# The second scan's inverse: two heads stacked in one product, column growth kept in 64 by 64 blocks

## The chip, the cores and the metric

The kernel runs on one core of a Trainium2 chip. The core's engines work side by side, each on its own stream of instructions, and wait for each other through semaphores: TensorE (PE) multiplies matrices, VectorE (DVE) and ScalarE (ACT) work on elements, GpSimd (POOL) too, and SyncE (SP) issues DMAs here. PE's array of 128 by 128 can be used as tiles: weights of 64 by 64 fill one of four quadrants, 64x128 (rows by columns) a row tile, 128x64 a column tile. The metric is the device time of one execution, in microseconds (us).

## The reference, cut to what matters

Two transformer blocks run one after the other. The change lies in the second, in the recurrence of its first branch (8 heads of 64 values, 1024 tokens):

```python
def rwkv7_scan(r, w, k, v, a_vec, b_vec):
    ...
    def step(state, inp):
        r_t, w_t, k_t, v_t, a_t, b_t = inp
        sa = jnp.einsum('bhvk,bhk->bhv', state, a_t)
        state = (state * w_t[:, :, None, :] + sa[..., None] * b_t[:, :, None, :]
                 + v_t[..., None] * k_t[:, :, None, :])
        y_t = jnp.einsum('bhvk,bhk->bhv', state, r_t)
        return state, y_t
```

Behind it stand a group norm over each head, a bonus, a gate and an output product; the other branch is an attention, and the two are merged:

```python
        br_a = (y_a * jax.nn.silu(z_a)) @ w_pa[l]
        br_b = (y_b * jax.nn.silu(z_b)) @ w_pb[l]
        merged = jax.nn.sigmoid(g_a) * br_a + jax.nn.sigmoid(g_b) * br_b
```

## The kernel before

`rwkv_scan` does the recurrence in 16 chunks of 64 tokens, two chunks (`par` 0 and 1) to a pair, so eight pairs `i`. Within a chunk the steps become products of matrices and the inverse of a unit lower triangular 64 by 64 matrix, one for each head. Heads are kept in four pairs `p` (RP = 4), `hh` is the head in the pair; so a pair of chunks has 16 inverses, and the two of one `hh` and `p` fill 128 partitions.

The inverse is grown in levels. `first_level` (L3264) and `first_inverse` (L3618) make blocks of 2 by 2. Each level `l` from 1 to 5 (LAST) doubles the blocks in three steps:
- Row products, `rows_of_level`, `y1_product` (L3270): the off-diagonal part of the matrix by the inverse so far, into a PSUM bank; DVE masks it (`mask_level`, L3624) into the buffer `y1s[l]`.
- Row growth, `q0_product` (L3276): the new lower blocks of the inverse, added by DVE (`grow_rows`, L3631). The last level has none.
- Column growth, `q1_product` (L3282): the same for the transposed inverse, added by `grow_cols` (L3637). This is what `apply_inverse` (L3368) uses.

All of these are 64x64 weights with 32 streamed columns, 16 of each for a level. The order on PE is written out by hand. Half of the column growth is put, one by one, between the row growth of the second heads (`hh` = 1), the other half between the row products of the next level:

```python
                for p, par in groups:
                    last = y1_product(i, l, 1, p, par)
                    if l > 1:
                        before = q1_product(i, l - 1, 1, p, par)
```

Between the levels stand, as fillers while DVE masks and adds, the steps of the next pair (`chunk_products`, L3236; `turn_values`, L3244; `turn_keys`, L3253; `first_level`) and the recurrent steps of the pair before (`values_through`, L3339; `read_state`, L3353; `apply_inverse`; `use_u`, L3376 to L3389).

In the last pair there is no next one, and four tiles of the attention's output product (`attention_tile`, L3082 to L3084, three matmuls each) stand there instead; four more stand between the last steps of the recurrence. `finish_outputs` does the rest of the attention's product, the branch's own product and the merge. Its gates (`GB_AT`) are loaded during the scan by SP. POOL clears the `y1s` buffers (L3476 to L3480), which must be zero where the mask doesn't write.

Of the kernel before, what the change touches and what calls it, by code (L numbers as in the profile page):

```python
# [16 lines left out]
P = 128  # L17
# [61 lines left out]
def constant_tile():  # L79
# [16 lines left out]
    for n in range(LEVELS):  # L96
        b = 1 << n
        lev.append(((il // b) % 2 == 1) & (t // b == il // b - 1))
# [2995 lines left out]
def rwkv_scan(nc, m):  # L3094
# [19 lines left out]
    mats_s = [w[:, 2048 * b + 2048:2048 * b + 4096].rearrange("p (d h a x) -> p d h a x", d=2, h=2, a=RP) for b in range(3)]  # L3114
# [3 lines left out]
    y1s = [None, m.xtra[:, 0:512], m.xtra[:, 512:1024], m.xtra[:, 1024:1536], t[:, 1024:1536], t[:, 3328:3840]]  # L3118
# [3 lines left out]
    COLS_BANK, U_BANK = 7, 4  # L3122
# [5 lines left out]
    def heads(ap):  # L3128
        return ap.rearrange("p (b a c) -> p b a c", a=RP, b=2)

    def hx(ap, p, hh):
        return heads(ap)[:, hh, p, :]
# [32 lines left out]
    def products_bank(n, par):  # L3165

        return 2 * (n % 2) if n else 2 + 2 * par

    def keys_bank(n):
        return 2 * (n % 2) if n else 6  # L3170
# [8 lines left out]
    def half_cell(p, at=0):  # L3179
        return slice(at + 32 * p, at + 32 * p + 32)  # L3180

    def rows_bank(i, hh):

        return 2 * (i % 2) + hh

    def q1_place(i, l, hh):

        return (COLS_BANK, 128 * hh) if l < LAST else (rows_bank(i, hh), 128)

    def rows_count(i, l, hh):  # L3190
        return 2 * ((LAST - 1) * i + l - 1) + hh + 1

    def cols_count(i, l, hh):
        return 2 * (LAST * i + l - 1) + hh + 1
# [7 lines left out]
    gb_loaded, attn_gated, attn_hi, attn_lo = S("gb_loaded"), S("attn_gated"), S("attn_hi"), S("attn_lo")  # L3202

    with nc.Block() as block:
        @block.sync
        def _(sp):
            for k in range(4):
                sp.wait_ge(mats_masked, 2 * k + 1)
                load_projected(sp, m, 13 + 4 + k, Z_AT + k, z_loaded[k])
            for k in range(4):  # L3210
                sp.wait_ge(mats_masked, 4 * k + 2)
                load_projected(sp, m, 21 + KT + k, GB_AT[k], gb_loaded)
            sp.wait_ge(attn_gated, 4)
            for k in range(4, KT):
# [7 lines left out]
            sp.wait_ge(gb_loaded, 16 * KT)  # L3222

        @block.tensor
        def _(pe):
            def chunk_products(n, par):
                if n and par:
                    pe.wait_ge(mats_masked, 4 * n + 2)
                elif n > 1:
                    pe.wait_ge(cols_grown, cols_count(n - 2, LAST, 1))  # L3230
                elif n:
                    pe.wait_ge(tok_copied, 4)
# [8 lines left out]
            def turn_values(n):  # L3241
                pe.wait_ge(mats_masked, 4 * n + 4)
                for p in range(RP):
                    last = nc.tensor.matmul(m.ps[:, rows_bank(n, 0), p * P:(p + 1) * P], m.chunk(RV + p, slice(n * P, (n + 1) * P)),  # L3244
# [12 lines left out]
            def first_level(n):  # L3257
# [3 lines left out]
                for p, par in groups:  # L3261
                    for hh in range(2):
                        o = tile64(par ^ hh)
                        last = nc.tensor.matmul(m.ps[tile64(par), rows_bank(n, hh), cell(p)], hx(x0, p, hh)[o], eye[o],  # L3264
                                                start=True, stop=True)
                last.then_inc(y1, 2)

            def y1_product(i, l, hh, p, par):
                r = tile64(par)
                return nc.tensor.matmul(m.ps[tile64(par ^ hh), rows_bank(i, hh), half_cell(p)],  # L3270
                                        mats_s[i % 3][r, par, hh, p, 64:128], blocks(hx(inv[i % 2], p, hh)[r], l, 0),
                                        start=True, stop=True)

            def q0_product(i, l, hh, p, par):
                o = tile64(par ^ hh)
                return nc.tensor.matmul(m.ps[tile64(par), rows_bank(i, hh), half_cell(p)], hx(invt[i % 2], p, hh)[o],  # L3276
                                        blocks(hx(y1s[l], p, hh)[o], l, 0), start=True, stop=True)

            def q1_product(i, l, hh, p, par):
                o = tile64(par ^ hh)  # L3280
                bank, at = q1_place(i, l, hh)
                return nc.tensor.matmul(m.ps[o, bank, half_cell(p, at)], hx(y1s[l], p, hh)[o],  # L3282
                                        blocks(hx(invt[i % 2], p, hh)[o], l, 1), start=True, stop=True)

            def rows_of_level(i, l):
                if l == 1:
                    pe.wait_ge(first_rows, 2 * i + 1)
                else:
                    pe.wait_ge(rows_grown, rows_count(i, l - 1, 0))
                for p, par in groups:  # L3290
                    last = y1_product(i, l, 0, p, par)
                last.then_inc(y1, 1)
                if l == 1:
                    pe.wait_ge(first_rows, 2 * i + 2)
                else:
                    pe.wait_ge(rows_grown, rows_count(i, l - 1, 1))
                    pe.wait_ge(cols_grown, cols_count(i, l - 1, 0))
                for p, par in groups:
# [3 lines left out]
                last.then_inc(y1, 1)  # L3302
                if l > 1:
                    before.then_inc(q1, 1)

            def growth_of_level(i, l):
                n = 2 * (LAST * i + l - 1)
                pe.wait_ge(y1_masked, n + 1)
                if l == 1:
                    pe.wait_ge(invt_ready, i + 1)  # L3310
                if l == LAST:
                    for hh in range(2):
                        if hh:
                            pe.wait_ge(y1_masked, n + 2)
                        pe.wait_ge(cols_grown, cols_count(i, l - 1, hh))
                        for p, par in groups:
                            last = q1_product(i, l, hh, p, par)
                        last.then_inc(q1, 1)
                    return
                for p, par in groups:  # L3320
                    last = q0_product(i, l, 0, p, par)
                last.then_inc(q0, 1)
                pe.wait_ge(y1_masked, n + 2)
                if l > 1:
                    pe.wait_ge(cols_grown, cols_count(i, l - 1, 1))
                for p, par in groups:
                    last = q0_product(i, l, 1, p, par)
                    other = q1_product(i, l, 0, p, par)
                last.then_inc(q0, 1)
                other.then_inc(q1, 1)  # L3330

            def values_through(c):
# [4 lines left out]
                for p in range(RP):  # L3337
                    for hh in range(2):
                        last = nc.tensor.matmul(m.ps[tile64(par ^ hh), U_BANK + 1, second_cell(p)],  # L3339
# [901 lines left out]
```

## Time and profile before

| what | value |
|---|---|
| time, median of 3 runs | 2393.38 us (2393.06 to 2396.27) |
| profiled execution, its own time | 2392.46 us |
| its span | 2390.4 us, mean granted clock of PE 0.995 |
| PE busy | 2336.9 us (98%), 15904 matmul records |
| DVE busy | 1633.0 us (68%) |
| ACT busy | 1011.6 us (42%) |
| POOL busy | 741.2 us (31%) |

The span is what the trace covers; the device time of the same execution is some 2 us more. Busy means that the engine has an instruction under way: matmuls overlap in the pipeline, so a PE that is busy for 98% need not be at its peak. L12 is line 12 of the kernel.

### The profile page before, as it was taken

The page shows a single profiled execution, that of the slowest core. Times are in us where ns is not written, and L with a number is a line of the kernel's source. Part 1 is how long each engine was busy: PE and PEld are TensorE (multiplying, and loading weights), DVE is VectorE, ACT ScalarE, POOL GpSimd, SP SyncE. Part 2 cuts the span into 40 slices and gives each one's busy share as a digit, 9 for nine tenths or more (in the row PEclk, how much of TensorE's full clock was granted, in tenths as well). Part 3 has the DMA queues.
Part 4 walks back from the last instruction along what each step waited for, and adds up shares of the span by engine and source line. Part 5 has one row for each costly group of instructions (what it writes and reads, how often), then busy time and mean ns, then how long its engine had stood idle before and what let it go on. Part 6 is the DMA issues. An engine that isn't in the chain of part 4 may idle for free. (4 is left out here: it accounts for less than half of the span.)

```text
span 2390.4 us, 40016 instructions
## 1 busy us (share of the span) xinstructions
PE 2336.9 (98%) x15904; PEld 1886.0 (79%) x15904; DVE 1633.0 (68%) x2642; ACT 1011.6 (42%) x1704; POOL 741.2 (31%) x400
## 2 busy tenths in 40 slices
PE   9999999999999999999999899999999998999998
PEld 6888888887888888888877558787787667987787
DVE  5113652289789787898685499999997764556742
ACT  5205553364344343455543365445433663223332
POOL 2222424410000000005573216456362302231874
PEclk9999999999999999999999999999999999999999
DMA  4112312154642735403234204242244302012523
GB/s 153 45 46 100 130 45 108 52 220 176 264 172 76 286 115 214 178 36 106 71 116 161 69 20 135 73 132 95 94 145 104 79 19 66 28 48 75 209 80 115
DMA packets 116280, 266.15 MB, mean 111 GB/s; under 512 B 34648, under 2 KB 48384, under 8 KB 108928
## 3 DMA queue, kind: packets, MB, share of 16 engines
q1 hardware_dynamic: 109184, 251.01, 30.8%
q10 hardware_dynamic: 6912, 12.59, 1.5%
q8 instruction: 127, 2.08, 0.4%
q14 instruction: 57, 0.47, 0.1%
HBM read 214.59 MB, written 50.02 MB: 111 GB/s over the span
## 5 line engine op out<-in xcount | busy, mean ns | idle before, releaser
L336 PE MATMUL ps<-region_rounded,weights_hi_by_slot 128*128 128x512 f32 x1264 | 501.4, 397 | 2.4 <-DVE region_rounded L2323 2.1
L338 PE MATMUL ps<-region_rounded,weights_lo_in_place 128*128 128x512 f32 x1264 | 492.4, 390 | 0.0
L337 PE MATMUL ps<-region_rounded,weights_hi_by_slot 128*128 128x512 f32 x1264 | 491.9, 389 | 0.0
L330 POOL TENSOR_TENSOR weights_lo_in_place<-wbuf,weights_hi_by_slot 128x1024 fp32r<-128x1024 f32 x127 | 313.9, 2474 | 453.8 <-ACT weights_hi_by_slot L323 424.9
L336 PEld LDWEIGHTS ps<-region_rounded,weights_hi_by_slot 128*128 128x128 f32 x1264 | 237.3, 188 | 62.5 <-issue 8.3
L337 PEld LDWEIGHTS ps<-region_rounded,weights_hi_by_slot 128*128 128x128 f32 x1264 | 237.4, 188 | 50.9 <-issue 3.3
L338 PEld LDWEIGHTS ps<-region_rounded,weights_lo_in_place 128*128 128x128 f32 x1264 | 237.3, 188 | 50.0
L323 ACT CAST weights_hi_by_slot<-wbuf 128x1024 fp32r<-128x1024 f32 x129 | 133.9, 1044 | 146.1 <-DMA wbuf<-w_o 47.7
L1935 POOL TENSOR_TENSOR tmp<-tmp 128x512 f32<-128x512 f32 x14 | 21.4, 1530 | 541.2 <-ACT tmp L1742 540.8
L1498 PE MATMUL ps<-region_rounded,weights_hi_by_slot 128*128 128x512 f32 x448 | 175.1, 391 | 2.9 <-DVE mod L2162 2.0
L2792 DVE MAX8 gcols<-region 128x8 f32<-128x384 f32 (+5 forms) x192 | 171.6, 894 | 6.6
L1498 PE MATMUL ps<-region_rounded 128*128 128x512 f32 x448 | 175.0, 391 | 1.1 <-DVE region_rounded L2035 1.1
L1500 PE MATMUL ps<-region_rounded 128*128 128x512 f32 x448 | 174.4, 389 | 0.0
L1499 PE MATMUL ps<-region_rounded,weights_hi_by_slot 128*128 128x512 f32 x448 | 174.3, 389 | 0.0
L1500 PE MATMUL ps<-region_rounded,weights_hi_by_slot 128*128 128x512 f32 x448 | 174.3, 389 | 0.0
L1499 PE MATMUL ps<-region_rounded 128*128 128x512 f32 x448 | 174.3, 389 | 0.0
L2794 DVE MATCH_REPLACE8 region<-gcols,region 128x384 f32<-128x384 f32 (+5 forms) x192 | 168.2, 876 | 0.0
L728 DVE TENSOR_TENSOR region<-ps,xtra 128x512 f32<-128x512 f32 x32 | 21.8, 689 | 126.2 <-PE ps L338 126.2
L2107 DVE TENSOR_TENSOR region<-ps,region 128x512 f32<-128x512 f32 x112 | 77.0, 688 | 42.6 <-PE ps L1500 42.6
L1498 PEld LDWEIGHTS ps<-region_rounded,weights_hi_by_slot 128*128 128x128 f32 x448 | 84.1, 188 | 22.4 <-DVE mod L2162 3.3
L2035 DVE TENSOR_TENSOR region_rounded<-region,region_rounded 128x512 fp32r<-128x512 f32 x140 | 99.1, 710 | 0.8 <-PE ps L1500 0.8
L1498 PEld LDWEIGHTS ps<-region_rounded 128*128 128x128 f32 x448 | 84.1, 188 | 19.4 <-DVE region_rounded L2035 2.1
(447 smaller groups left out, 4807.7 us busy)
## 6 DMA issues: line engine op xcount, KB each, us to landing
region_rounded<-scratch_mlp_lo SPq DMA_DIRECT2D x21, 1024.0 KB, 4.9
region_rounded<-scratch_mlp_hi SPq DMA_DIRECT2D x21, 1024.0 KB, 6.9
wbuf<-w_hn SPq DMA_DIRECT2D x37, 512.0 KB, 4.0
wbuf<-w_mlp SPq DMA_DIRECT2D x32, 512.0 KB, 5.8
region<-w_mlp SPq DMA_DIRECT2D x32, 512.0 KB, 6.9
region<-xT SPq DMA_DIRECT2D x24, 512.0 KB, 5.7
wbuf<-w_in SPq DMA_DIRECT2D x24, 512.0 KB, 3.5
xtra<-w_ada SPq DMA_DIRECT2D x48, 256.0 KB, 3.0
```

Source lines behind the costliest of these rows:

```text
L323: self.nc.scalar.copy(self.hi_tile(n), self.m.raw4[:, n % SLOTS, :]).then_inc(self.hi_ready, 1)
L330: self.nc.gpsimd.tensor_tensor(self.m.lo4[:, n % SLOTS, :], self.m.raw4[:, n % SLOTS, :], self.hi_tile(n).bitcast(F32), ALU.subtract).then ...
L336: nc.tensor.matmul(out, m.hi4[:, s, w], m.rounded(hi + k, half(hf)), start=(k == 0), stop=False)
L337: nc.tensor.matmul(out, m.hi4[:, s, w], m.rounded(lo + k, half(hf)), start=False, stop=False)
L338: return nc.tensor.matmul(out, m.lo4[:, s, w], m.rounded(hi + k, half(hf)), start=False, stop=(k == KT - 1))
L1498: nc.tensor.matmul(out, mlp.ring_hi(s)[:, w], mlp.hi(f, i, k), start=first, stop=False, skip_group_check=onto)
L1499: nc.tensor.matmul(out, mlp.ring_hi(s)[:, w], mlp.lo(f, i, k), start=False, stop=False, skip_group_check=onto)
L1500: last = nc.tensor.matmul(out, mlp.ring_lo(s)[:, w], mlp.hi(f, i, k), start=False, stop=(k == 3), skip_group_check=onto)
L2035: nc.vector.tensor_tensor(mlp.lo(f, i, o), mlp.raw(f, i, o), mlp.hi(f, i, o).bitcast(F32), ALU.subtract).then_inc(mlp.op_lo, 1)
L2107: nc.vector.tensor_tensor(x, mlp.bank2(o) if i in (P2, P5, P3) else mlp.bank1(o), x, ALU.add).then_inc(mlp.taken, 1)
L2792: nc.vector.max(top8, x).then_inc(topk_step, 1)
L2794: nc.vector.match_replace(x, top8, x, TAKEN).then_inc(topk_step, 1)
```

## The change

- `y1_product` takes both heads of a pair as weights: 64x128 instead of 64x64, with 64 streamed columns; 8 products a level instead of 16, in four places of banks 0 to 3.
- `q0_product` takes both heads stacked over the 128 partitions: 128x64, 64 streamed columns, 8 instead of 16. The `y1s` buffers hold the two heads in a layout with zero blocks for that: ten buffers of 512 columns instead of five. Three of the attention's gate chunks (`GB_AT[0]` to `[2]`) lend their place, and are loaded after the last column growth.
- `q1_product` stays 64x64, 16 a level, and comes behind all of the row growth of its level in a piece.
- `first_level` is 8 products of 128x64 with 128 streamed columns, instead of 16.
- Products of chunks, turned tiles and the first level go to banks 6 and 7 (`FIRST_BANK`) in all pairs.
- DVE's masks take two head pairs `q` at once; `grow_cols` is one operation for a level.
- POOL clears the buffers of level 1 first, the others after the first inverse.
- Around the scan: in the last pair all fillers are norm sums (group norm of the outputs so far); the four attention tiles that stood there go to the tail, and the tail's four to `finish_outputs`. Group norm reciprocals and scales move with that, the scales to the first place on DVE in the finish.

```diff
-    mats_s = [w[:, 2048 * b + 2048:2048 * b + 4096].rearrange("p (d h a x) -> p d h a x", d=2, h=2, a=RP) for b in range(3)]
+    mats_s = [w[:, 2048 * b + 2048:2048 * b + 4096].rearrange("p (d x a h c) -> p d x a h c", d=2, h=2, x=2, a=RP) for b in range(3)]
...
+    y1s_halves = [m.xtra[:, 0:512], m.xtra[:, 512:1024], m.xtra[:, 1024:1536], t[:, 1024:1536], t[:, 3328:3840],
+                  m.chunk(GB_AT[0], half(0)), m.chunk(GB_AT[0], half(1)), m.chunk(GB_AT[1], half(0)), m.chunk(GB_AT[1], half(1)),
+                  m.chunk(GB_AT[2], half(0))]
+    y1s = [None] + [y1s_halves[2 * l:2 * l + 2] for l in range(LEVELS - 1)]
...
+    def both_heads(l, p, par):
+        at = P * (2 * par + p % 2)
+        return y1s[l][p // 2][:, at:at + P]
...
+    def y1_place(p, par):
+        return 2 * (p // 2) + par, slice(256 * (p % 2), 256 * (p % 2) + 64)
+    def y1_cells(q):
+        return m.ps[:, 2 * q:2 * q + 2, :].rearrange("r d (g x) -> r (d g) x", g=2)[:, :, 0:64]
+    def q0_place(p):
+        return 2 * (p // 2), slice(64 * (p % 2), 64 * (p % 2) + 64)
+    def q1_place(l, p, par):
+        at = 32 * (2 * (p % 2) + par)
+        return (2 * (p // 2), slice(at, at + 32)) if l == LAST else (3, slice(P * (p // 2) + at, P * (p // 2) + at + 32))
...
-    groups = [(p, par) for p in range(RP) for par in range(2)]
+    groups = [[(p, par) for p in (2 * q, 2 * q + 1) for par in range(2)] for q in range(2)]
...
-            for k in range(4):
-                sp.wait_ge(mats_masked, 4 * k + 2)
-                load_projected(sp, m, 21 + KT + k, GB_AT[k], gb_loaded)
+            load_projected(sp, m, 21 + KT + 3, GB_AT[3], gb_loaded)
...
+            sp.wait_ge(cols_grown, cols_count(NPAIR - 1, LAST, 1))
+            for k in range(3):
+                load_projected(sp, m, 21 + KT + k, GB_AT[k], gb_loaded)
...
+                for p, par in groups[0] + groups[1]:
+                    at = P * (p % 2)
+                    last = nc.tensor.matmul(m.ps[tile64(par), FIRST_BANK + p // 2, at:at + P], stacked(x0, p, par),
+                                            m.const("ident"), start=True, stop=True)
                 last.then_inc(y1, 2)
-            def y1_product(i, l, hh, p, par):
+            def y1_product(i, l, p, par):
...
+                bank, cols = y1_place(p, par)
+                both = mats_s[i % 3][r, par, 1, p, :, :].rearrange("p h c -> p (h c)")
+                return nc.tensor.matmul(m.ps[:, bank, cols], both, blocks(by_heads(inv[i % 2], p)[r], l, 0), start=True, stop=True)
+            def q0_product(i, l, p, par):
+                bank, cols = q0_place(p)
+                return nc.tensor.matmul(m.ps[tile64(par), bank, cols], stacked(invt[i % 2], p, par),
+                                        blocks(both_heads(l, p, par), l, 0), start=True, stop=True)
+            def q1_product(i, l, p, par, hh):
+                o = tile64(hh)
+                bank, cols = q1_place(l, p, par)
+                return nc.tensor.matmul(m.ps[o, bank, cols], both_heads(l, p, par)[o, 64 * hh:64 * hh + 64],
+                                        blocks(stacked(invt[i % 2], p, par)[o], l, 1), start=True, stop=True)
             def rows_of_level(i, l):
...
-                for p, par in groups:
-                    last = y1_product(i, l, 1, p, par)
-                    if l > 1:
-                        before = q1_product(i, l - 1, 1, p, par)
-                last.then_inc(y1, 1)
-                if l > 1:
-                    before.then_inc(q1, 1)
+                for q in range(2):
+                    if l == 1:
+                        pe.wait_ge(first_rows, 2 * i + q + 1)
+                        if i:
+                            pe.wait_ge(cols_grown, cols_count(i - 1, LAST, q))
+                    else:
+                        pe.wait_ge(rows_grown, rows_count(i, l - 1, q))
+                        if q:
+                            pe.wait_ge(cols_grown, cols_count(i, l - 1))
+                    for p, par in groups[q]:
+                        last = y1_product(i, l, p, par)
+                    last.then_inc(y1, 1)
...
             def growth_of_level(i, l):
                 n = 2 * (LAST * i + l - 1)
...
-                for p, par in groups:
-                    last = q0_product(i, l, 1, p, par)
-                    other = q1_product(i, l, 0, p, par)
-                last.then_inc(q0, 1)
-                other.then_inc(q1, 1)
...
+                for q in range(2):
+                    pe.wait_ge(y1_masked, n + q + 1)
+                    for p, par in groups[q]:
+                        if l < LAST:
+                            last = q0_product(i, l, p, par)
+                        else:
+                            for hh in range(2):
+                                last = q1_product(i, l, p, par, hh)
+                    last.then_inc(q0 if l < LAST else q1, 1)
+                if l < LAST:
+                    for p, par in groups[0] + groups[1]:
+                        for hh in range(2):
+                            last = q1_product(i, l, p, par, hh)
+                    last.then_inc(q1, 1)
...
-            attention_tiles(1, (0,))
             apply_inverse(2 * NPAIR - 2)
-            attention_tiles(1, (1,))
+            attention_tiles(0, (0,))
             use_u(2 * NPAIR - 2)
             values_through(2 * NPAIR - 1)
             read_state(2 * NPAIR - 1)
-            attention_tiles(1, (2,))
+            attention_tiles(0, (1,))
             apply_inverse(2 * NPAIR - 1)
-            attention_tiles(1, (3,))
+            attention_tiles(0, (2,))
             use_u(2 * NPAIR - 1)
+            attention_tiles(0, (3,))
...
+            def clear(l):
+                for q in range(2):
+                    nc.gpsimd.memset(y1s[l][q], 0.0).then_inc(y1_cleared, 1)
+            clear(1)
...
+            def mask_level(i, l, q):
+                lv = compact(m.const("levels")[:, l * RL:(l + 1) * RL], l).unsqueeze(1).to_broadcast([P, RP, RL >> l, 1 << l])
+                dve.wait_ge(y1, 2 * (LEVELS * i + l) + q + 1)
+                if i == 0:
+                    dve.wait_ge(y1_cleared, 2 * l)
+                nc.vector.tensor_tensor(blocks(y1s[l][q], l, 0).rearrange("r (a n) s -> r a n s", a=RP),
+                                        y1_cells(q).rearrange("r a (n s) -> r a n s", s=1 << l), lv, ALU.mult).then_inc(y1_masked, 1)
...
+            def grow_cols(i, l):
+                x = blocks(invt[i % 2], l, 1)
+                dve.wait_ge(q1, cols_count(i, l))
+                nc.vector.tensor_tensor(x, x, compact(m.ps[:, 3, 0:256], l), ALU.add).then_inc(cols_grown, 1)
...
-            for j in (2, 3):
+            for j in (1, 2, 3):
...
+            for n in range(3):
+                gn.scale(dve, n)
+            gn.invert(dve, 3)
+            gn.scale(dve, 3)
```

What moves on PE, as the order of its instructions in the program. The names: L3276 and L3282 before are row and column growth, L3236 chunk products; after, L3286 is the row product, L3251 the chunk products, L3290 and L3296 row and column growth, L3370 is `apply_inverse`. The size is that of the output, and xN counts equal instructions. First the growth of a level in the middle of a pair, before:

```order
L3236 MATMUL ps<-region 128x128 x8
L3276 MATMUL ps<-xtra,tmp 64x32 x9
L3282 MATMUL ps<-tmp,xtra 64x32
L3276 MATMUL ps<-xtra,tmp 64x32
L3282 MATMUL ps<-tmp,xtra 64x32
```

Row and column growth take turns from the ninth on. The same place after the change:

```order
L3286 MATMUL ps<-tmp,wbuf 128x64 x8
L3251 MATMUL ps<-region 128x128 x8
L3290 MATMUL ps<-xtra,tmp 64x64 x8
L3296 MATMUL ps<-tmp,xtra 64x32 x16
L3370 MATMUL ps<-tmp 64x64 x8
```

The row growth is 8 products, and the 16 of the column growth follow in one piece. Next the end of a pair, from the last of the row products of level 5 on (L3264 is the first level of the next pair, L3376 to L3389 `use_u`), before:

```order
L3270 MATMUL ps<-tmp,wbuf 64x32
L3282 MATMUL ps<-tmp 64x32
L3264 MATMUL ps<-con,tmp 64x64 x16
L3376 MATMUL ps<-region,tmp 64x64 x8
L3383 MATMUL ps<-region 64x64 x8
L3389 MATMUL ps<-wbuf,region 64x64 x8
L3282 MATMUL ps<-tmp 64x32 x16
```

And after (L3278 is the first level, L3378 to L3391 `use_u`):

```order
L3286 MATMUL ps<-tmp,wbuf 128x64 x8
L3278 MATMUL ps<-con,tmp 64x128 x8
L3378 MATMUL ps<-region,tmp 64x64 x8
L3385 MATMUL ps<-region 64x64 x8
L3391 MATMUL ps<-wbuf,region 64x64 x8
L3296 MATMUL ps<-tmp,region 64x32 x16
```

No column growth stands among the row products any more, and the first level has half as many instructions. Last the end of the scan on PE, before:

```order
L3368 MATMUL ps<-tmp 64x64 x8
L3082 MATMUL ps<-region_rounded,weights_hi_by_slot 128x512
L3083 MATMUL ps<-region_rounded,weights_hi_by_slot 128x512
L3084 MATMUL ps<-region_rounded,weights_lo_in_place 128x512
L3376 MATMUL ps<-region,tmp 64x64 x8
L3389 MATMUL ps<-wbuf,region 64x64 x8
```

And after, where L3083 to L3085 are the attention tile's three matmuls:

```order
L3370 MATMUL ps<-tmp 64x64 x8
L3083 MATMUL ps<-region_rounded,weights_hi_by_slot 128x512
L3084 MATMUL ps<-region_rounded,weights_hi_by_slot 128x512
L3085 MATMUL ps<-region_rounded,weights_lo_in_place 128x512
L3378 MATMUL ps<-region,tmp 64x64 x8
L3391 MATMUL ps<-wbuf,region 64x64 x8
L3083 MATMUL ps<-region_rounded,weights_hi_by_slot 128x512
L3084 MATMUL ps<-region_rounded,weights_hi_by_slot 128x512
L3085 MATMUL ps<-region_rounded,weights_lo_in_place 128x512
```

One attention tile now stands behind the last `use_u`, and none ahead of the next to last `apply_inverse`.

## Rows read from the trace of the kernel before

**Rows 1.** Windows: stretch, us, busy us (instructions) by engine, PEclk, DMA, GB/s:

```profile
1995.00:2200.00 205.00, 191.93 (x5784) 171.62 (x5784) 112.42 (x322) 50.83 (x95) 59.73 (x55) 0.97 0.14 45
2051.10:2072.50 21.40, 20.18 (x708) 18.90 (x706) 11.53 (x37) 5.83 (x11) 6.58 (x6) 1.00 0.11 28
2200.00:2222.00 22.00, 20.16 (x81) 15.07 (x82) 10.00 (x7) 12.22 (x16) 8.27 (x6) 1.00 0.97 344
```

**Rows 2.** Waits, 1995 to 2200: engine, line, releaser; sum us, count, longest:

```profile
DVE xtra L3624 <- PE ps L3270: 28.1, 37, 2.5
...
PE ps L3270 <- DVE tmp L3631: 1.1, 2, 0.5
```

**Rows 3.** Groups by line and form, PE, 1995 to 2200:

```profile
L3282 PE MATMUL ps<-tmp 64*64 64x32 f32 x512 | 20.3, 222 | 1.1 <-issue 1.1
```

**Rows 4.** Timeline of PE in one pair: start us, us, line, weights, streamed:

```profile
2077.40 0.69 PE L3276 MATMUL ps<-xtra,tmp 64*64 64x32 f32 x22
...
2078.35 0.66 PE L3376 MATMUL ps<-region,tmp 64*64 64x64 f32 x16
...
2080.03 0.69 PE L3270 MATMUL ps<-tmp,wbuf 64*64 64x32 f32 x22
...
2081.08 1.16 PE L3244 MATMUL ps<-con,region 128*128 128x128 f32 x8
...
2086.29 0.63 PE L3276 MATMUL ps<-tmp 64*64 64x32 f32 x18
...
2087.16 0.25 PE L3368 MATMUL ps<-tmp 64*64 64x64 f32 x1
...
2087.67 0.24 PE L3270 MATMUL ps<-tmp,wbuf 64*64 64x32 f32 x1
...
2088.55 0.26 PE L3264 MATMUL ps<-con,tmp 64*64 64x64 f32 x1
...
2088.62 0.69 PE L3264 MATMUL ps<-con,tmp 64*64 64x64 f32 x30
2089.11 0.66 PE L3376 MATMUL ps<-region,tmp 64*64 64x64 f32 x16
2089.70 0.69 PE L3383 MATMUL ps<-region 128*64 128x64 f32 x16
...
2091.56 0.95 PE L3282 MATMUL ps<-tmp 64*64 64x32 f32 x26
...
2092.47 0.34 PE L3339 MATMUL ps<-region,wbuf 64*64 64x64 f32 x4
...
2093.81 0.90 PE L3270 MATMUL ps<-tmp,wbuf 64*64 64x32 f32 x32
2094.64 1.16 PE L3236 MATMUL ps<-region 64*128 64x128 f32 x16
2095.74 0.69 PE L3276 MATMUL ps<-xtra,tmp 64*64 64x32 f32 x22
...
2096.58 0.27 PE L3368 MATMUL ps<-tmp 64*64 64x64 f32 x1
```

**Rows 5.** Timeline of PE ahead of the scan:

```profile
1991.95 1.97 PE L2905 MATMUL ps<-region,wbuf 128*64 128x128 f32 x32 [1.10 <-ACT region L2958]
```

**Rows 6.** Timeline of PE at the end of the kernel:

```profile
2342.17 0.95 PE L3839 MATMUL ps<-con,tmp 128*128 128x1 f32 x8
```

**Rows 7.** Groups by line, DVE, 1995 to 2200:

```profile
L3618 DVE TENSOR_TENSOR tmp<-ps,con 128x256 f32<-128x256 f32 x16 | 6.0, 420 | 5.4 <-PE ps L3264 5.3
```

**Rows 8.** Timeline of PE, end of the scan and finish:

```profile
2191.38 0.50 PE L3082 MATMUL ps<-region_rounded,weights_hi_by_slot 128*128 128x512 f32 x1
...
2192.29 0.68 PE L3376 MATMUL ps<-region,tmp 64*64 64x64 f32 x16
...
2221.89 0.50 PE L3082 MATMUL ps<-region_rounded,weights_hi_by_slot 128*128 128x512 f32 x1 [1.71 <-POOL weights_lo_in_place L330]
```

More of the change, by code:

```diff
@@ L3126, in tile64, with by_heads, stacked @@
         return slice(64 * q, 64 * q + 64)
[L3128 to L3132, printed above, removed]
+    def by_heads(ap, p):
+        return ap[:, P * p:P * p + P]
+    def stacked(ap, p, par):
+        return ap[:, P * p + 64 * par:P * p + 64 * par + 64]
+    def both_heads(l, p, par):
+        at = P * (2 * par + p % 2)
+        return y1s[l][p // 2][:, at:at + P]
     def cell(p):
@@ L3243, in turn_values @@
                 for p in range(RP):
-                    last = nc.tensor.matmul(m.ps[:, rows_bank(n, 0), p * P:(p + 1) * P], m.chunk(RV + p, slice(n * P, (n + 1) * P)),
+                    last = nc.tensor.matmul(m.ps[:, FIRST_BANK, p * P:(p + 1) * P], m.chunk(RV + p, slice(n * P, (n + 1) * P)),
                                             m.const("centre"), start=True, stop=True)
@@ L3338, in values_through @@
                     for hh in range(2):
-                        last = nc.tensor.matmul(m.ps[tile64(par ^ hh), U_BANK + 1, second_cell(p)],
-                                                mats_s[c // 2 % 3][k, par, hh, p, 64:128], values(c, p, hh, k),
+                        last = nc.tensor.matmul(m.ps[tile64(hh), U_BANK + 1, second_cell(p)],
+                                                mats_s[c // 2 % 3][k, par, 1, p, hh, :], values(c, p, hh, k),
                                                 start=(p == 0), stop=False, skip_group_check=True)
@@ L3516, in _ @@
                                         eye.unsqueeze(1).to_broadcast([P, 2 * RP, RL]), ALU.add).then_inc(invt_ready, 1)
+                if i == 0:
+                    for l in range(2, LEVELS):
+                        clear(l)
             attention_work(NPAIR - 1)
@@ L3639, in masks, with grow_last_cols @@
+            def grow_last_cols(i, q):
+                x = blocks(invt[i % 2][:, 256 * q:256 * q + 256], LAST, 1)
+                dve.wait_ge(q1, cols_count(i, LAST, q))
+                nc.vector.tensor_tensor(x, x, compact(m.ps[:, 2 * q, 0:P], LAST), ALU.add).then_inc(cols_grown, 1)
             def masks(i, l):
-                mask_level(i, l, 0)
-                mask_level(i, l, 1)
-                if l > 1:
-                    grow_cols(i, l - 1, 1)
+                for q in range(2):
+                    mask_level(i, l, q)
@@ L3645, in growth @@
             def growth(i, l):
-                if l < LAST:
-                    for h in range(2):
-                        grow_rows(i, l, h)
-                    grow_cols(i, l, 0)
-                else:
-                    for h in range(2):
-                        grow_cols(i, l, h)
+                for q in range(2):
+                    if l < LAST:
+                        grow_rows(i, l, q)
+                    else:
+                        grow_last_cols(i, q)
+                if l < LAST:
+                    grow_cols(i, l)
@@ L3707, in _ @@
                 growth(i, 5)
-            gn.invert(dve, 2, (1, 2, 3))
-            gn.invert(dve, 3, (0,))
+            gn.invert(dve, 0, (3,))
+            gn.invert(dve, 1, (0, 1, 2))
             add_state(2 * NPAIR - 2)
-            gn.invert(dve, 3, (1, 2, 3))
-            for n in range(1, RP):
-                gn.scale(dve, n)
+            gn.invert(dve, 1, (3,))
+            gn.invert(dve, 2, range(4))
 F_GA, F_X, F_Z, F_BONUS, F_HI = 0, 8, 12, 8, 20
```

197 lines of the change are left out of this document (62 added, 135 removed).

## The prediction

> **What bounds the kernel now.** I read the stretches first, to see how full TensorE (PE) is in the scan; then the waits, to see who waits for whom; then the timeline of one pair of chunks, for the pace of each tile form.
>
> The scan runs from 1995 to 2200 us of the span. PE is busy 191.9 of 205 us there, and 20.2 of 21.4 us in a pair without a long stall [rows 1]. A matmul's bar is 0.22 us long, though its successor may start much sooner [rows 3], so "busy" alone proves little; the waits prove more. VectorE (DVE) waits 28.1 us for the row products, PE waits 1.1 us for the growth that DVE adds (L3631) [rows 2]. So DVE waits for PE: a pair costs what PE's records cost, one after another, and a DVE operation costs nothing unless it gets much later.
>
> What does a record cost? A float32 matmul leaves two records. From start to start I read, taking 0.22 for the last bar of a row:
> - 64x64 tiles, 32 columns streamed, only the two quadrants on the diagonal in use (L3282 at 2091.56, the last level's column growth): 26 records in 0.95: 0.029 us each [rows 4].
> - 64x64 on all four quadrants (the 30 records of L3264 in 0.69): 0.016 each [rows 4]. So quadrants really work side by side, and the quadrant is the resource: a record holds its own for some 0.06.
> - 128x64, 64 streamed (L3383): 0.69 less 0.22 over 15 steps, 0.031 [rows 4]. With 128 streamed (L2905): 1.97 less 0.22 over 31 steps, 0.056 [rows 5]. Two column tiles side by side; 128 streamed columns cost twice what 64 do.
> - 64x128, 128 streamed (L3236): 1.16 less 0.22 over 15 steps, 0.063 with the slow first steps in it [rows 4]. Two row tiles.
> - Where the tile's shape changes the next record starts late: the last start of L3376 is at 2089.11+0.66-0.22 = 2089.55, L3383 starts at 2089.70. That is 0.15 instead of some 0.03, so a change of shape costs about 0.12 [rows 4].
>
> **The change on PE, by sections of a pair.** Before, from [rows 4]: row products to the next section 0.83 (first level, 2093.81 to 2094.64), 1.05 (third, 2080.03 to 2081.08; I take it for second and fourth too), 0.88 (fifth, 2087.67 to 2088.55): 0.83+3*1.05+0.88 = 4.86. Growth 0.84 (first, from 2095.74), 0.95 (second, from 2077.40), 0.87 (fourth, from 2086.29): mean 0.89 for four levels, and 0.91 for the fifth (2091.56 to 2092.47): 4.46. First level 0.56 (2088.55 to 2089.11). Together 9.88 us. These are cheap because half of the column growth (L3282) runs on the diagonal quadrants while row products (L3270) or row growth (L3276) run on the other two.
>
> After:
> - Row products: 8 of 64x128 instead of 16 of 64x64, 64 streamed columns instead of 32. No row has this form. Lower bound 0.031 a record (as 128x64 with 64 columns), upper 0.11 (two row tiles that don't overlap at all). The deciding row is L3839: 128x128 weights with *one* streamed column, eight records in 0.95 less 0.22 over seven steps, 0.104 each [rows 6]. Streaming can't cost that; getting 128 weight columns in does. So a stacked product holds its row tile for about 0.11 whatever it streams, and two run side by side: 0.055 a record, near the pace of L3236. 16 records: 0.88 a level. Half as many products, each twice as long: nothing is gained.
> - Row growth: 8 of 128x64 instead of 16, the form of L3383: 16*0.031 = 0.50.
> - Column growth: still 16 of 64x64, all on the diagonal, and now alone: 32*0.029 = 0.93, as the last level already shows.
> - First level: 8 of 128x64 with 128 streamed, the form of L2905: 16*0.055 = 0.88 instead of 0.56.
> - Shape changes, at 0.12 to 0.13: into the row products at four levels (at the fifth there was one before), out of them to turned values, turned keys and first level, from row to column growth at four levels, and after the first level.
>
> Sum: rows 5*0.88+4*0.13+3*0.12 = 5.28; growth 4*(0.50+0.12+0.93)+0.93 = 7.13; first level 0.88+0.12 = 1.00. 13.41 against 9.88: **+3.53 us a pair**; eight pairs, the last without a first level (0.44 less): +27.8.
>
> The Trainium skill, in TensorE: Matmul & The Clock Gate, section LDWEIGHTS (loading the stationary operand), says that a weight load takes P/1.2 ns, where P is the columns and not the rows, the same for 32x128 as for 128x128. That speaks against stacking two heads: an estimate from it is 107 ns for a record of a stacked product, 53 ns with two row tiles side by side, and the sum would be within 1 us of the one above. The trace agrees as far as L3839's 0.104 goes; no row has 64x128 weights with few columns.
>
> **Off PE.** DVE's masks take 256 columns instead of 128, as L3618 with 0.42 us [rows 7]; column growth is one operation of 256 for two of 128. That hides: row growth must be added before the next level's row products, and now the column growth's 0.93 on PE lies between. The new edge is that the second half of the next row products waits for the one column addition: 0.22 (the last bar) and 0.42, 0.64 without the handovers, against at least 0.51 (the shortest filler, L3368 at 2087.16 to 2087.67 [rows 4]) + 0.13 (switch) + 0.44 (first half) on PE. Covered by 0.4; uncovered, it would cost its lack four times a pair. The first pair has no filler: a wait of 0.2 four times, in place of the 1.1 for L3631 [rows 2]: -0.3. Banks: chunk products, turned tiles and first level of all pairs now share banks 6 and 7; each is read before the next is written, as it had to be before. POOL clears ten buffers instead of five; eight come after the first inverse, and a level needs only its own two.
>
> Around the scan: four attention tiles leave the scan and are done in the finish. A tile takes 0.91 in the scan with its switch (2191.38 to 2192.29 [rows 8]) and 3*0.25 = 0.75 in the finish (20.16 us for 81 matmuls [rows 1]). They also gave cover while ACT copies: between nothing and one tile (0.91) is bare now; I take 0.8, since the last steps of the scan each wait for the one before. In the finish PE waits 1.71 for the low weights from POOL [rows 8], a chain from loads that start with the finish; four tiles, 3.0 us, now fill that. -3.6+0.8+3.0-1.7 = -1.5. Norm sums, reciprocals and scales only change place: the scales now run first on DVE in the finish, where it is busy 10 of 22 us [rows 1]. Three gate loads move behind the last column growth: 1.5 MB, at the 344 GB/s of the finish [rows 1] 4.6 us, while PE still has the tail of the scan, from before 2191 to 2200 [rows 1, 8], ahead of their first use in the finish; on SP only two weight loads stand behind them.
>
> Sum: 27.8-0.3-1.5 = +26.0. The profiled execution took 2392.46 us, 0.9 below the median of 2393.38, so 2418.
>
> **Rivals.**
> - *Loads hidden* (row products at 0.031): 16*0.024*40 = 15.4 less, +10.6: 2403. For it: 64x64 tiles work side by side with no loss. Against: L3839.
> - *Two row tiles one after another* (0.11): 16*0.055*40 = 35 more: 2453. Against: L3236 at 0.063.
> - *PE pays by the record, not by the quadrant*, the other side: 480 records in 9.88 us are 0.0206 each, and a pair has 160 fewer: -3.3 a pair, -26 in eight: 2366. It decides if column growth alone runs well below 0.029. For it: the mixed sections hold 48 records in 0.89 to 1.05, 0.019 to 0.022, whatever the mix. Against: the same 64x64 tiles take 0.029 on two quadrants and 0.016 on four. The Trainium skill has such a rule in TensorEngine Tiling (Array Packing), section Instruction Overhead: some 60 cycles for each matmul, however few its columns; at 2.4 GHz an estimate is 25 ns, 4 us a pair. The trace disagrees wherever four quadrants are in use (0.016).
> - *No change*: loads hidden (+10.6), and a stream of fewer instructions loses half of its gaps and slow-clock stretches: 13 us of the scan aren't busy, and a mean clock of 0.97 is worth some 6 us [rows 1]. +10.6-9.5 gives 2394.
>
> **Numbers.** Forecast 0.66, loads hidden 0.13, one after another 0.05, by the record 0.08, no change 0.08. About 0.2% (4.8 us) is what a measurement of this kernel can tell. Faster 0.08, same 0.08, slower 0.84. The forecast's own range is 2408 to 2432 (the shape changes, 12 a pair, at 0.05 to 0.2: -7 to +8; gaps 5 either way). With the loads hidden and half of the no-change case it is 2396 to 2434.
>
> **What would show it.** A pair of about 25 us instead of 21.4; row products 0.055 a record from start to start; column growth at 0.029 and alone; a late start of 0.1 or more at each new change of shape; DVE still waiting for PE; the wait for low weights in the finish gone. The prediction is wrong if a pair stays under 22 us, if row products run at 0.03, or if PE waits for DVE in every level.

## The result, and the profile after

The changed kernel takes 2402.14 us (median of 6 runs, 2400.89 to 2403.61) against 2393.22 of the kernel before, run beside it (2390.19 to 2396.27): 8.9 us more, a ratio of 1.003 with a 95% interval of 1.0019 to 1.0041. It is slower, by a third of what was forecast (2418). From the page after: the span, and PE's busy time and instructions.

```profile
span 2401.8 us, 37442 instructions
...
PE 2357.2 (98%) x14624; PEld 1902.8 (79%) x14624; DVE 1642.2 (68%) x2607; ACT 1010.9 (42%) x1704; POOL 743.7 (31%) x407
```

PE has 1280 matmul records less than before and is busy 20 us longer. How it works now stands in the timeline of PE (start, length, line, weights, streamed), one level and the end of a pair, which answers to [rows 4]: L3286 are the row products, L3251 chunk products, L3290 row growth, L3296 column growth, L3370 `apply_inverse`, L3278 the first level.

```profile
2076.63 1.11 PE L3286 MATMUL ps<-tmp,wbuf 64*128 64x64 f32 x16
2077.58 1.11 PE L3251 MATMUL ps<-region 64*128 64x128 f32 x16
2078.62 0.69 PE L3290 MATMUL ps<-xtra,tmp 128*64 128x64 f32 x16
2079.24 1.06 PE L3296 MATMUL ps<-tmp,xtra 64*64 64x32 f32 x29
2080.08 0.27 PE L3370 MATMUL ps<-tmp 64*64 64x64 f32 x1
...
2095.35 1.11 PE L3286 MATMUL ps<-tmp,wbuf 64*128 64x64 f32 x16
2096.39 1.09 PE L3278 MATMUL ps<-con,tmp 128*64 128x128 f32 x16
2097.42 0.68 PE L3378 MATMUL ps<-region,tmp 64*64 64x64 f32 x16
```

From start to start: row products 0.95 for 16 records, 0.059 each (forecast 0.055); row growth 0.62 with its change of shape (0.62); column growth 0.84 to the first record of the next section (0.93 for all of it); first level 1.03 (1.00). Before, these took 0.83 to 1.05, some 0.89 (each with half of the column growth in it) and 0.56 [rows 4].

Now the pairs. The windows run from the first row product of a pair to that of the next, the last one to the end of the last `use_u`; the columns are those of [rows 1]. After:

```profile
2006.71:2026.93 20.22, 19.98 (x400) 18.02 (x401) 11.83 (x31) 3.28 (x5) 7.66 (x9) 1.00 0.27 80
2051.78:2076.63 24.85, 24.53 (x563) 22.61 (x560) 13.24 (x34) 5.82 (x11) 6.53 (x6) 1.00 0.01 3
...
2176.04:2209.64 33.60, 32.31 (x661) 25.84 (x658) 22.47 (x42) 10.55 (x18) 4.72 (x2) 1.00 0.22 80
```

All six pairs in the middle take 24.85, near the forecast of about 25. The kernel before, cut in the same way, with 6.83 us of its second pair apart:

```profile
2003.89:2025.01 21.12, 17.14 (x560) 15.68 (x562) 10.58 (x35) 3.28 (x5) 6.52 (x6) 1.00 0.29 102
2025.01:2049.16 24.15, 23.85 (x728) 22.54 (x725) 12.02 (x38) 5.83 (x11) 6.54 (x6) 0.86 0.07 25
2025.25:2032.08 6.83, 6.83 (x151) 6.54 (x149) 2.69 (x8) 0.94 (x2) 2.79 (x2) 0.50 0.11 42
2049.16:2071.64 22.48, 21.26 (x727) 19.86 (x724) 11.91 (x38) 5.83 (x11) 6.58 (x6) 1.00 0.11 28
2093.81:2115.84 22.03, 21.24 (x727) 19.82 (x724) 11.93 (x38) 4.88 (x10) 6.54 (x6) 1.00 0.09 28
2138.90:2164.48 25.58, 23.65 (x731) 20.81 (x728) 14.90 (x41) 7.30 (x14) 8.87 (x7) 1.00 0.15 45
2164.48:2199.40 34.92, 33.02 (x817) 27.16 (x812) 24.29 (x51) 7.50 (x14) 4.86 (x2) 0.90 0.10 33
```

There the reader sees what the forecast left in its base. A pair of before takes 22.0 to 25.6 us, not 21.4 (the 25.58 and the 23.1 ahead of it hold three norm sums, which the change moves to the last pair). The 21.40 of [rows 1] is no whole pair: it has 708 of the 727 records of the 22.48 above, and a stall in it:

```profile
2067.82 0.56 PE L3376 MATMUL ps<-region,tmp 64*64 64x64 f32 x11 [0.87 <-issue]
```

Two stretches run at the lower of PE's two clock levels (0.50 is 1.2 GHz; one is the third row), so that the mean is 0.86 in the second pair and 0.90 in the last. The same two pairs with the same records take 21.40 and 32.49 us at full clock in a later run of this kernel with its loads in pieces: 2.75 and 2.43 less. The number of such stretches differs between executions: of the 76 of this kernel that ran beside the experiments, the 7 with a mean clock of 0.998 took 2388.5 us in the mean, the 16 with 0.995 took 2394.4. After, the clock is 1.00 in every pair. The waits of PE from 2003 us on say the same, before:

```profile
PE ps L3389 <- issue: 2.0, 3, 0.9
...
PE ps L3276 <- issue: 1.6, 1, 1.6
PE ps L3282 <- issue: 1.5, 2, 1.1
...
PE ps L3353 <- DVE tmp L3658: 1.2, 1, 1.2
...
PE ps L3376 <- issue: 0.9, 1, 0.9
...
PE ps L3264 <- issue: 0.5, 1, 0.5
```

and after, to 2212 us:

```profile
PE ps L3370 <- issue: 0.5, 1, 0.5
...
PE ps L3290 <- DVE xtra L3637: 0.2, 1, 0.2
```

"Issue" means that PE waited for nothing that the profile shows. These stalls of before (6.5 us together) are gone, and so is the wait for L3658 (1.2) in the last pair. The 0.5 of after is new: it stands ahead of the last `apply_inverse`, where an attention tile stood before, and the kernel before with those tiles moved has it too.

By stretches, before to after: first row product at 2003.89 and 2006.71 (+2.8; 2.4 of that lie ahead of the scan, and versions with the same code there start it between 2003.6 and 2006.7); first pair 21.12 to 20.22 (-0.9); the next six 139.5 to 149.1 (+9.6); last pair and tail 34.92 to 33.60 (-1.3); the rest 191.0 to 192.2 (+1.2). The sum is the difference of the spans, 11.4.

### The profile page after: what moved, and what is told of

Same layout as the page of the kernel before. It is cut to its first block and busy times, and to the rows that moved or that the text cites. A ratio compares the mean times of both kernels' runs of the same rounds, so it can differ in the third digit from the quotient of the medians.

```text
span 2401.8 us, 37442 instructions
## 1 busy us (share of the span) xinstructions
PE 2357.2 (98%) x14624; PEld 1902.8 (79%) x14624; DVE 1642.2 (68%) x2607; ACT 1010.9 (42%) x1704; POOL 743.7 (31%) x407
## 5 line engine op out<-in xcount | busy, mean ns | idle before, releaser
L1936 POOL TENSOR_TENSOR tmp<-tmp 128x512 f32<-128x512 f32 x14 | 21.4, 1530 | 541.3 <-ACT tmp L1743 540.9
```

## The experiments

Two questions: does the pace of the forms hold, and what took the stalls and the slow clock away? **Theory A**: PE's instruction stream was dense before (727 records in 22.03 us, one each 0.030) and is sparser now (564 in 24.85, one each 0.044), so PE runs dry, that is, has no instruction at hand, less often. **Theory B**: the stalls came from something else that the change moved, loads or places in the program. **Theory C**: PE pays by the record after all. Each ratio below is to the kernel before, run beside it.

**Unused products on the idle quadrants.** The changed kernel, with this beside each column-growth product:

```diff
                 bank, cols = q1_place(l, p, par)
+                nc.tensor.matmul(m.ps[tile64(1 - hh), 1, 128:160], both_heads(l, p, par)[o, 64 * hh:64 * hh + 64],
+                                 blocks(stacked(invt[i % 2], p, par)[o], l, 1), start=True, stop=True)
                 return nc.tensor.matmul(m.ps[o, bank, cols], both_heads(l, p, par)[o, 64 * hh:64 * hh + 64],
```

> The changed kernel with a second, unused product beside each column-growth product, on the two quadrants that the column growth leaves idle: 80 products (160 records) a pair, as many as the change took away; nothing of the result changes. Theory A (the forecast pace was right, and what it got back is the stalls and slow-clock stretches of a dense instruction stream): the array does them beside the others, a pair stays near 24.9 us, but PE's issue waits come back (0.5 us in the scan now, some 8 before) and the clock drops below 1.00 in places: 2406 to 2416. Theory B (the stalls of before had other causes: loads, positions): 2401 to 2404. Theory C (PE pays for each record): 160*8*0.015 = 19 us more, 2421.

Measured 2410.51 us, 1.0063 (1.0041 to 1.0085). The windows show two pairs of it, and a part of the second:

```profile
2101.23:2126.16 24.93, 24.61 (x724) 22.67 (x721) 13.27 (x34) 4.89 (x10) 6.54 (x6) 1.00 0.07 25
2126.16:2156.57 30.41, 27.81 (x724) 25.55 (x721) 13.34 (x34) 5.93 (x12) 6.54 (x6) 0.89 0.12 38
2137.21:2144.04 6.83, 6.83 (x86) 6.25 (x86) 2.18 (x6) 2.58 (x5) 0.00 (x0) 0.50 0.01 2
```

The first of them takes 24.93 with 160 records more than the 24.85 of the changed kernel: on quadrants that are idle, records cost next to nothing, and theory C falls. The second pair takes 30.41, with a clock of 0.50 for 6.8 us. What came ahead of that is in the waits of PE:

```profile
PE ps L3380 <- issue: 2.3, 1, 2.3
...
PE ps L3393 <- issue: 1.3, 1, 1.3
```

Stalls are back with the number of instructions, as theory A has it. The 2.3 us ended at 2136.32, and the clock fell at 2137.21.

**Row products split.** The changed kernel, with 64x64 weights and the same 64 streamed columns:

```diff
-                both = mats_s[i % 3][r, par, 1, p, :, :].rearrange("p h c -> p (h c)")
-                return nc.tensor.matmul(m.ps[:, bank, cols], both, blocks(by_heads(inv[i % 2], p)[r], l, 0), start=True, stop=True)
+                for hh in range(2):
+                    last = nc.tensor.matmul(m.ps[tile64(hh), bank, cols], mats_s[i % 3][r, par, 1, p, hh, :],
+                                            blocks(by_heads(inv[i % 2], p)[r], l, 0), start=True, stop=True)
+                return last
```

> The changed kernel with its row products as 16 of 64x64 weights and the same 64 streamed columns, on all four quadrants, instead of 8 of 64x128. Theory A (128 weight columns set the pace of a stacked product): a level's row products from 0.95 to 0.52 us, and no change of shape ahead of them: 2.1 to 2.6 us less a pair, 17 to 21 in eight, so 2381 to 2386; if the denser stream brings stalls back, up to 2392. Rival (the 64 streamed columns set it, or the number of records): no gain, 2402 or more.

Measured 2389.15 us, 0.9977 (0.9963 to 0.999). Timeline of PE, a level's row products and the next section:

```profile
2055.86 0.69 PE L3286 MATMUL ps<-tmp,wbuf 64*64 64x64 f32 x32
2056.48 1.16 PE L3259 MATMUL ps<-con,region 128*128 128x128 f32 x8
```

Twice as many records in 0.62 us, instead of 1.04 ahead of the same section, though each quadrant streams as many columns: the 128 weight columns of a stacked product were its price. An undisturbed pair of this run takes 22.69, 2.16 less; of the 17.3 that eight would give, 13.0 arrive. PE has two issue stalls of 1.2 us again, and four new waits for the column addition in the first pair, 1.2 together.

**First level split**, its two heads in two banks:

```diff
-                    at = P * (p % 2)
-                    last = nc.tensor.matmul(m.ps[tile64(par), FIRST_BANK + p // 2, at:at + P], stacked(x0, p, par),
-                                            m.const("ident"), start=True, stop=True)
+                    for hh in range(2):
+                        o = tile64(hh)
+                        last = nc.tensor.matmul(m.ps[tile64(par), FIRST_BANK + hh, 64 * p:64 * p + 64], stacked(x0, p, par)[o], eye[o],
+                                                start=True, stop=True)
...
```

DVE's reading of the two banks and PE's wait for it change with that.

> The changed kernel with the first level as 16 products of 64x64 with 64 streamed columns, the two heads in two banks, as before the change. By the pace of the forms: 1.03 to 0.56 us and one change of shape less, 0.5 a pair, 2398. Rival (the first level is hidden behind the copies it waits for): 2402.

Measured 2397.88 us, 1.0014 (1.0001 to 1.0027), 4.3 less than the changed kernel. Timeline of PE, first level and the next section:

```profile
2091.64 0.69 PE L3279 MATMUL ps<-con,tmp 64*64 64x64 f32 x32
2092.15 0.65 PE L3379 MATMUL ps<-region,tmp 64*64 64x64 f32 x16
```

0.51 from start to start instead of 1.03: the term is right.

**The attention's tiles alone.** The kernel before, with `for j in (1, 2, 3)` in the finish and without the four lines `attention_tiles(1, ...)`.

> The kernel before, with only this part of the change: the four attention tiles of the scan's tail are done in the finish. By the term of the forecast: -3.6+0.8+3.0-1.7 = -1.5, 2392. Rival (a part of the gain that the forecast lacks came from here): 6 us less or more, 2387 or under.

Measured 2392.87 us, 0.9997 (0.9981 to 1.0013): near the forecast's 2392, and no hidden gain.

**Where the stalls come from.** The stream's density alone doesn't say why PE runs dry where it does. In the DMA view (queue: packets, MB, share of 16 engines) instruction packets of 16 KB stand in a queue of their own. The kernel before, from 2010.9 to 2016.5 us, has this line alone:

```profile
q1 hardware_dynamic: 815, 1.57, 78.9%
```

Three loads of SP, 512 KB each, and not one instruction packet. From 2016.5 to 2018.9 there is one:

```profile
q8 instruction: 1, 0.02, 2.8%
```

and the timeline of PE has its longest stall there:

```profile
2018.96 0.47 PE L3276 MATMUL ps<-tmp 64*64 64x32 f32 x13 [1.56 <-issue]
```

With the unused products the same stands ahead of the stall of 2.3 us: from 2127.4 to 2133.8 a gate and a weight load, no instruction packet,

```profile
q1 hardware_dynamic: 398, 1.04, 48.5%
```

and one from 2133.8 to 2136.3:

```profile
q8 instruction: 1, 0.02, 2.4%
```

Packets and stalls belong together: in the traces of all versions, the 31 issue stalls of over 0.3 us in the scan (without the 0.5 ahead of the last `apply_inverse`) all end 1.26 to 1.55 us after one of these packets has landed, while the packets start mostly 3.5 to 6.5 us apart. So what PE waits for there is its next instructions.

So theory A was narrowed to **A1**: an instruction fetch that comes during a burst of loads starts only when the burst is over, and a dense stream has used up what it had by then. So theory B's loads would set the place of the long stalls, and the density whether they come at all. To test it SP's loads in the scan were cut into pieces of 128 KB, each started by another level of the inverse. The lines that make and start the pieces:

```diff
...
+            def quarter(n, chunk, q, loaded):
+                h, s = divmod(q, 2)
+                cols = slice(256 * s, 256 * s + 256)
+                sp.dma_start(m.chunk(chunk)[:, 512 * h + 256 * s:512 * h + 256 * s + 256], m.d["hn_out"][n][h][:, cols]).then_inc(loaded, 16)
...
+                for q in range(4):
+                    sp.wait_ge(y1, 2 * (LEVELS * k + q + 1) + 2)
+                    quarter(13 + 4 + k, Z_AT + k, q, z_loaded[k])
...
```

First try, in three kernels: the unused products, both splits together, and the kernel before. Both splits with the loads as they were went along.

> The changed kernel with the unused products of the earlier run, and SP's loads during the scan cut into pieces of 128 KB, each started by another level of the inverse, instead of bursts of 0.5 to 1 MB. Theory A1 (an instruction fetch that comes while a burst is under way starts only behind it, and a dense stream runs dry in the meantime): the stalls of 2.3 and 1.3 us behind the bursts go, and with the first the stretch of 6.8 us at half the clock (3.4): 7 less, 2402 to 2405. Rival A2 (a dense stream stalls whatever the loads do): 2408 to 2413.

> Both splits and the loads in pieces. Theory A1: the two stalls of 1.2 us that stood behind bursts in the run with the row split go too: 2381 to 2384. Rival A2: as with both splits alone, 2384 to 2386.

> The kernel before with only the loads in pieces of 128 KB. Theory A1: the stalls of 1.6 and 1.1 us in the first pair, behind the burst from 2011.6 to 2016.5, go, and with them the slow-clock stretch from 2025.3 (3.4 us), and the 0.9 at 2148: 5 to 7 less, 2386 to 2389. Rival A2: 2392 to 2395.

> The changed kernel with both splits: row products and first level as 64x64 on all four quadrants. If the terms add (2389.2 less the 4.3 of the first level's split): 2384 to 2386. Rival (the stream gets denser, and what the pace gains is lost to stalls): 2388 or more.

The three with pieces measured 2452.35 (1.0230, 1.0213 to 1.0248), 2421.62 (1.0112, 1.0094 to 1.0129) and 2425.12 us (1.0117, 1.0099 to 1.0134): both theories missed. The waits of the last show why:

```profile
POOL region L3494 <- DMA region<-scratch_hn_out: 79.9, 4, 22.9
...
PE ps L3262 <- ACT region L3540: 29.4, 4, 7.8
```

The pieces of the attention's gates came a pair too late: POOL waited 79.9 us for them, and through ACT's copies PE waited 29.4. This told nothing on A1, only that these loads can't come a pair later. Both splits with whole loads took 2384.06 us, 0.9949 (0.9935 to 0.9962); in a window of one pair

```profile
2067.30:2089.29 21.99, 21.67 (x664) 20.11 (x662) 12.82 (x34) 5.83 (x11) 6.55 (x6) 1.00 0.10 28
```

that is 21.99, and of the issue stalls only one of 0.8 and one of 0.3 stand in its pairs, besides the 0.5 at the scan's end. So density doesn't order the versions alone: here a record comes each 0.033 us, with the unused products each 0.034, and those had stalls of 2.3 and 1.3. Where a fetch falls against a burst differs too; that wasn't tested by itself.

Second try, the gates a pair earlier (the first gate's four pieces together, ahead of the loop):

```diff
...
-                    quarter(13 + 4 + k, Z_AT + k, q, z_loaded[k])
+                    if k < 3:
+                        quarter(13 + 5 + k, Z_AT + 1 + k, q, z_loaded[k + 1])
...
```

> As the earlier run of the unused products with the loads in pieces, but with the attention's gates a pair earlier, so that POOL has them in time (that run measured POOL waiting for them). Theory A1 (a fetch that comes during a burst starts only behind it, and a dense stream runs dry): no stall of 1 us or more and no slow-clock stretch in the scan, 2402 to 2405. Rival A2 (a dense stream stalls whatever the loads do): 2408 to 2413.

Measured 2404.31 us, 1.0045 (1.003 to 1.0059): A1. PE's only issue stall besides the 0.5 at the scan's end, and the pair that had taken 30.41:

```profile
PE ps L3395 <- issue: 0.8, 1, 0.8
```

```profile
2125.70:2150.62 24.92, 24.59 (x724) 22.66 (x720) 13.27 (x34) 5.93 (x12) 6.56 (x6) 1.00 0.13 41
```

> The kernel before with the loads in pieces, the attention's gates in time. Theory A1: the stalls of 1.6 and 1.1 us in the first pair go, with the slow clock behind them (3.4), and the 0.9 at 2148; the small ones of 0.4 to 0.9 without a load near them stay: 2386 to 2389. Rival A2: 2392 to 2396.

Measured 2387.26 us, 0.9971 (0.9959 to 0.9984): A1 again, 7.3 us for the kernel before by its loads alone. Its first two pairs and its last, without a slow stretch in the scan:

```profile
2005.35:2023.43 18.08, 16.66 (x560) 15.41 (x562) 10.40 (x35) 3.28 (x5) 6.54 (x6) 1.00 0.21 62
2023.43:2044.83 21.40, 21.05 (x728) 19.73 (x724) 11.91 (x38) 5.83 (x11) 6.55 (x6) 1.00 0.19 53
2158.37:2190.86 32.49, 30.62 (x817) 24.95 (x812) 23.98 (x51) 7.52 (x14) 4.87 (x2) 1.00 0.14 43
```

18.08 instead of 21.12, 21.40 at full clock instead of 24.15, and 32.49 instead of 34.92. Where no instruction packet had started from 2009.8 to 2016.5, they now start at 2010.7, 2014.4 and 2018.3. Issue stalls of 0.9, 1.0 and 0.5 stay. The one of 1.0 supports A1: SP's order let four pieces go together there, a burst of 0.52 MB from 2082.0 to 2084.7; the next instruction packet started at 2084.9, and PE stood still:

```profile
2087.52 0.33 PE L3402 MATMUL ps<-wbuf,region 128*64 128x64 f32 x2 [1.00 <-issue]
```

> Both splits with the loads in pieces, the attention's gates in time. Both splits alone had only stalls of 0.8 and 0.4 us left, so by both theories 2382 to 2385; more than 2386 would say that the pieces themselves cost something.

Measured 2384.64 us, 0.9959 (0.9946 to 0.9972): nothing gained over whole loads, as expected.

> The changed kernel with the loads in pieces, the attention's gates in time. Theory A1 with the sparser stream: its fetches come late behind the bursts too, but PE does not run dry in the meantime, so there is nothing to gain: 2400 to 2403. Rival (bursts cost every version alike, as the kernel before gained 7 of them): 2395 to 2397.

Measured 2402.03 us, 1.0035 (1.0022 to 1.0049): the bursts cost the changed kernel nothing.

## Why the prediction was wrong, point by point

- **Direction and mechanism: right.** Half as many products, each twice as long, and the column growth without a partner: a pair went from 21.40 undisturbed (the kernel before with the loads in pieces) to 24.85, +3.45 against a forecast of +3.53. By the three pairs of before without norm sums or a slow stretch, 21.6 to 21.7 less their stalls, it is +3.1 to +3.3. That the 21.40 of [rows 1] is the same figure is luck, since that stretch is no whole pair and has a stall in it.
- **Row products: right.** 0.059 a record against 0.055. The deciding row, L3839 [rows 6], carried over to a form of which no row existed; the split (0.62 for twice the records) shows that it is the weight columns. The Trainium skill's P/1.2 ns for a weight load of P columns (TensorE: Matmul & The Clock Gate, section LDWEIGHTS (loading the stationary operand)) gave an estimate of 0.053, and the trace agrees within 0.006. So *loads hidden* was wrong, though its 2403 is what came out, by luck; *one after another* was wrong as well.
- **Quadrants and not records: right.** 160 records more a pair on idle quadrants: +0.08 us. The Trainium skill's 60 cycles for each matmul (TensorEngine Tiling (Array Packing), section Instruction Overhead) don't show as an issue cost here.
- **First level: right** (1.03 to 0.51 when undone, 4.3 us in all). **Around the scan: right** in size (-1.5 forecast; the move alone measured 1.3 less, but its interval includes zero), and the 1.71 for low weights [rows 8] is gone: the rest of the kernel takes 1.2 more with 3.0 of tiles in it.
- **The step that failed: the base of the sum.** The forecast added its difference to a profiled time that held the stalls and slow stretches of all pairs, as if they stayed ("gaps 5 either way"). They went: issue stalls 6.5, two slow stretches 2.75+2.43 = 5.2, the wait for L3658 1.2, together 12.9. 26.0-12.9 = 13.1, beside 8.9 by the medians, and 9.0 by the spans without the 2.4 ahead of the scan. Of the 4 that are left some 3 lie in the pairs, whose pace was put a little too high: in the first pair +2.14 (18.08 to 20.22) instead of 3.53-0.3 = 3.2, and in six more up to 0.4 each; the rest stays open. The terms of the forecast's own range give 2406 to 2431 rather than 2408 to 2432; neither reaches 2402. The *no change* rival named the loss, but only by half (9.5 of 19) and only together with hidden loads.
- **DVE's new edges: right.** PE waits for DVE 0.2 in all levels from the second on. But "the reciprocals only change place" was not free of effect: the 1.2 for L3658, DVE's state update in the last pair, went with them; that they were its cause is only argued (the tiles' move alone left it).
- **That fewer instructions removed the stalls** is shown from both sides: with as many as before they return (+8.4), and cutting the bursts takes 6.2 of that back, 7.3 from the kernel before, and nothing from the changed kernel. That PE's stalls are waits for instructions is read from the traces, by the packets behind which they end. That a fetch has to wait behind a burst is only argued: it fits the packets' times in the scan, but not everywhere (see the end).

## What to carry to other kernels

Price a tile form by the rows nearest to it in weight columns and in streamed columns, not in instructions: stacking two heads over the columns doubles what a product loads, and gives nothing where all quadrants can be filled. Then look at what the base time holds besides the pace: stalls and slow-clock stretches belong to the old order and must be forecast as a term of their own. Of the changes tried here, the stacked row growth with row products and first level in 64x64 is the best version (2384.06, against 2393.22 before and 2402.14 changed; the loads in pieces add nothing to it). Loads cut into pieces are worth 7 us to the kernel before, if each still lands in time: a pair later they cost it 29.

## What the runs showed of the hardware

In two places of the scan no instruction packet started while a burst of SP's loads was under way: none in 5.6 us with 1.57 MB, none in 6.4 us with 1.04 MB at their end, and one right behind each. It isn't so everywhere: in the finish of the kernel before one started at 2202.7 amid loads, here from 2202.0 to 2203.2:

```profile
q1 hardware_dynamic: 254, 0.46, 99.8%
q8 instruction: 1, 0.02, 5.0%
```

PE's 31 issue stalls of over 0.3 us ended 1.26 to 1.55 us behind the landing of such a packet.

The granted clock went to 0.50 for 6.83 us behind stalls of PE: of 1.6 and 1.1 us (before), and of 2.3 us (unused products). The first such stretch cost 2.75 us beside the stalls, by the same pair at full clock. Stalls of 1.2 us went either way: one such wait stood where the clock fell in the last pair of before; the same wait in the run with the loads in pieces, and two in the run with the row products split, had no drop (1.00 in the whole scan).
